# Convolution weights spread ahead of the low halves, and a gate/up loop with its high and low products grouped

## The chip, the cores and the metric

One core of one Trainium2 chip. The metric is the device time of one execution in microseconds, as the median of several runs; less is better.

## The reference

Two transformer blocks on 256 tokens of width 1024, all in float32. What matters here is the feed-forward network, which occurs several times, and the convolution branch of the first mixer:

```python
def _swiglu(x, wg, wu, wd):
    return (jax.nn.silu(x @ wg) * (x @ wu)) @ wd      # 1024 -> 2816 -> 1024

def _conv_module(u, gate, w, b, ln_g, ln_b):          # 512 channels, 31 taps, causal
    a = u * jax.nn.sigmoid(gate)
    y = lax.conv_general_dilated(a, w..., feature_group_count=CONV_CH) + b
    ...                                               # layer norm and silu over channels

def _mixer_even(h, w_in, ...):
    z = h @ w_in                                      # u, gate, q, k, v
    a_out = _conv_module(u, gate, ...)
    b_out = _swa_sinks(q, k, v, sinks)
    return jnp.concatenate([a_out, b_out], axis=-1) @ w_out
```

## The kernel before

Weights stream from HBM in pieces of 128 x 2048 floats through a ring of three slots. ScalarE rounds each piece to a high half (`w_hi`, L653), VectorE subtracts it to get the low half (`w_lo`, L1014), and TensorE multiplies high by high, high by low and low by high, which keeps float32 accuracy. In the gate/up loop `xt` holds the activations' high and low halves side by side, so one product of 512 columns with `w_hi` does two of the three and one of 256 columns with `w_lo` the third; two pieces make a chunk, and a down product of one piece follows. In the first mixer the projection chunks a0, a1, q0 and kv run on TensorE in this order. Half of the convolution's channels go by 31 taps on VectorE (14 after a0, 17 after a1), the other half by TensorE (`conv_late`) with weights that VectorE has spread into `conv_stand` (L1227 of the profile), after small transposes at the head of a0. TensorE begins a1 only when `conv_stand` is made. Each engine works through its own list in program order, so a statement's place in VectorE's list sets what it waits behind.

Of the kernel before, what the change touches and what calls it, by code (L numbers as in the profile page):

```python
# [29 lines left out]
ALU = mybir.AluOpType  # L30
# [3 lines left out]
P = 128  # L34
S = 256
T = S // P
D = 1024
KB = D // P
# [29 lines left out]
N_CONST = 30  # L68
# [3 lines left out]
TURNS = 8  # L72
PE_CB = 2
# [89 lines left out]
def program(nc, A, out):  # L163
# [5 lines left out]
    with ExitStack() as ctx:  # L169
# [9 lines left out]
        w_lo = [sb(f"w_lo{i}", [P, PIECE], F32R) for i in range(RING)]  # L179
# [4 lines left out]
        xt_hi, xt_lo = xt[:, :, 0:S], xt[:, :, S:2 * S]  # L184
# [48 lines left out]
        conv_stand = vt[:, :, :].rearrange("p t n -> p (t n)").rearrange("p (g n) -> p g n", n=32)  # L233
# [7 lines left out]
        by_32 = sb("by_32", [P, 32])  # L241
# [29 lines left out]
        ps = ctx.enter_context(nc.psum_tensor("ps", [P, 8, 512], F32))  # L271
# [5 lines left out]
        GU_LAST, GU_LOOP = (4, 5), 4  # L277
# [7 lines left out]
        hi_made = sem("hi_made")  # L285
# [8 lines left out]
        consts_made = sem("consts_made")  # L294
# [29 lines left out]
        by_32_made = sem("by_32_made")  # L324
        lf_step = sem("lf_step")
        conv_turned = sem("conv_turned")
        a_made = sem("a_made")
        conv_ready = sem("conv_ready")
        conv_stands = sem("conv_stands")
# [668 lines left out]
        def _(dve):  # L998
# [209 lines left out]
            def proj(s):  # L1208
                m, form, what = s["mixer"], s["form"], s["what"]
                last = s["piece"] + s["n"] - 1  # L1210
                after = steps[steps.index(s) + 1]
                if after["kind"] == "again":
                    lo_upto(last + RING - 2)
                    turn(after, 0, 1)
                    lo_upto(last + RING - 1)
                    turn(after, 2, 3)
# [2 lines left out]
                    for u in range(AHEAD[m]):  # L1219
                        tops(m, u)  # L1220
                lo_upto(last + RING - (after["kind"] != "proj"))
                if what == "a0":
                    dve.wait_ge(consts_made, N_CONST)
                    dve.wait_ge(by_32_made, 1)
                    dve.wait_ge(conv_turned, 1)
                    n = 4 * PE_CB * TURNS
                    nc.vector.tensor_tensor(conv_stand, ps[:, 7, S:S + n].unsqueeze(2).to_broadcast([P, n, 32]),  # L1227
                                            by_32[:, :].unsqueeze(1).to_broadcast([P, n, 32]), ALU.mult)\
                        .then_inc(conv_stands, 1)
                if what[0] == "a":  # L1230
                    group = int(what[1])
                    dve.wait_ge(proj_read, s["chunk"] + 1)
# [6 lines left out]
                if form == "gates":  # L1239
# [3 lines left out]
                    for t in range(T):  # L1243
                        ins = nc.vector.tensor_tensor(z[:, t, :], z[:, t, :], z_bias[:, :], ALU.add)
# [7 lines left out]
                    if m == MLSTM:  # L1252
                        for part in range(3):
                            ins = nc.vector.tensor_copy(ig_rows[:, :, :, 8 * part:8 * part + 4], by_pair(z, 0, 8))
                        for sign in range(2):
                            ins = nc.vector.memset(lf_rows[:, :, :, 24 * sign:24 * sign + 8], 0.0)
# [4 lines left out]
                    for t in range(T):  # L1261
                        ins = nc.vector.scalar_tensor_tensor(
                            out=lf_rows[:, t, :, 24:24 + n_f // 2], in0=by_pair(z, f0, n_f)[:, t], scalar=0.0,
                            in1=by_pair(z_ln, f0, n_f)[:, t], op0=ALU.min, op1=ALU.subtract)
# [236 lines left out]
            for s in steps:  # L1501
                k = s["kind"]
# [20 lines left out]
        def _(pe):  # L1523
# [19 lines left out]
            def split(p, more=0):  # L1543
                pe.wait_ge(lo_made, p + 1 + more)
# [61 lines left out]
            def ffn(s):  # L1606
                f, p = s["index"], s["piece"]

                def gate_up(q, more=0, banks=None, between=lambda: None):

                    for half in range(2):
                        slot = (q + half) % RING
                        split(q + half, more)
                        for k in range(4):
                            kb = 4 * half + k
                            col = [slice(512 * k + b * P, 512 * k + (b + 1) * P) for b in range(4)]
                            if banks:
                                ins = threes([(ps[:, banks[b // 2], (b % 2) * S:(b % 2 + 1) * S],  # L1620
                                               xt_hi[:, kb, :], xt_lo[:, kb, :], w_hi[slot][:, col[b]],
                                               w_lo[slot][:, col[b]], (kb, b % 2) == (0, 0),
                                               (kb, b % 2) == (KB - 1, 1)) for b in (0, 2, 1, 3)], stands="w")
                                continue
                            for b in range(4):
                                nc.tensor.matmul(ps[:, GU_LOOP + b, :], w_hi[slot][:, col[b]], xt[:, kb, :],  # L1626
                                                 start=kb == 0, stop=False)
                            for b in range(4):
                                ins = nc.tensor.matmul(ps[:, GU_LOOP + b, 0:S], w_lo[slot][:, col[b]],  # L1629
                                                       xt_hi[:, kb, :], start=False, stop=kb == KB - 1)  # L1630
                        ins.then_inc(piece_used, 1)
                        if half == 0:
                            between()

                def down_block(q, k, t, odd, start=False, stop=False):

                    h = (slice(None), k, slice(t * P, (t + 1) * P))
                    col = [slice(k * D + n * 512, k * D + (n + 1) * 512) for n in range(2)]
                    return threes([(ps[:, 2 * t + n, :], ht_hi[odd][h], ht_lo[odd][h], w_hi[q % RING][:, col[n]],
                                    w_lo[q % RING][:, col[n]], start and k == 0, stop and k == 1)  # L1640
                                   for n in range(2)])

                def down(chunk, q, odd, more=0, start=False):
                    pe.wait_ge(ht_lo_made, f * NC + chunk + 1)
                    split(q, more)
                    for k in range(2):
                        for t in range(T):
                            ins = down_block(q, k, t, odd, start)
                    ins.then_inc(piece_used, 1)

                def step(c, q, odd, more=0):

                    pe.wait_ge(up_scaled, (NC - 1) * f + c - 1)
                    gate_up(q, more)
                    down(c - 1, q + 2, 1 - odd, more)

                def rows_between():

                    pe.wait_ge(hid_made, (NC + 1) * f + T)
                    for k in range(2):  # L1660
                        for t in range(T):
                            ins = nc.tensor.transpose(ps[:, HT_BANK, k * S + t * P:k * S + (t + 1) * P],
                                                      hid[:, t, k * P:(k + 1) * P], ident[:, :])
                    ins.then_inc(ht_turned, 1)
                    pe.wait_ge(r_diag_made, f + 1)
                    for t in range(T):
                        ins = nc.tensor.matmul(ps[:, R_BANK, t * P:(t + 1) * P], ones[:, :], r_diag[:, t, :],
                                               start=True, stop=True)
                    ins.then_inc(r_row_turned, 1)

                if f == 0:
                    pe.wait_ge(consts_made, N_ONES)
                first_product(s, GU_BANKS[0], True)
                gate_up(p + 2, banks=GU_BANKS[1], between=rows_between)
                pe.wait_ge(r_row_made, f + 1)
                down(0, p + 4, 0, start=True)
                with pe.Fori(2, NC - 1, 2) as c:
                    step(c, p + 5, 0, 3 * (c - 2))
                    step(c + 1, p + 5, 1, 3 * (c - 1))

                q = p + 3 * NC - 2
                pe.wait_ge(up_scaled, (NC - 1) * f + NC - 2)
                gate_up(q - 2, banks=GU_LAST)
                pe.wait_ge(ht_lo_made, f * NC + NC - 1)
                split(q)
                down_block(q, 0, 0, 1)
                down_block(q, 1, 0, 1)
                down_block(q, 0, 1, 1)  # L1690
                pe.wait_ge(ht_lo_made, f * NC + NC)
                split(q + 1)
                down_block(q + 1, 0, 0, 0)
                down_block(q + 1, 1, 0, 0, stop=True).then_inc(y_tile0, 1)
                down_block(q, 1, 1, 1).then_inc(piece_used, 1)
                down_block(q + 1, 0, 1, 0)
                down_block(q + 1, 1, 1, 0, stop=True).then_inc(piece_used, 1)
# [278 lines left out]
            for s in steps:  # L1976
                k = s["kind"]
# [40 lines left out]
```

## Time and profile before

| what | value |
|---|---|
| median of 3 runs | 1679.24 us (1676.64 to 1679.41) |
| profiled execution: its own time, its span | 1678.89 us, 1677.1 us |
| granted TensorE clock, mean | 0.984 |
| busy: TensorE, its weight loads | 1585.1 us (95%), 1372.1 us (82%) |
| busy: VectorE, ScalarE, GpSimd | 1033.6 us (62%), 817.8 us (49%), 52.3 us (3%) |
| chain that ended last: TensorE, VectorE, ScalarE | 86%, 6%, 5% |
| matmuls of L1626 (high, 512 columns) | 1536, busy 418.2 us |
| matmuls of L1629 (low, 256 columns) | 1536, busy 244.1 us |

The span is that of the profiled execution on the chip; a share is busy time over the span. The chain is followed back from the last instruction, at each step to what released it.

### The profile page before, as it was taken

To read this page: it belongs to the slowest core of one execution; us is meant where nothing else is said; L and a number is where in the kernel's file an instruction comes from. 1 tells how busy PE (TensorE), PEld (TensorE's weight loads), DVE (VectorE), ACT (ScalarE), POOL (GpSimd) and SP (SyncE) were. 2 spreads that over 40 slices of the span, in tenths; PEclk is the share of its full clock that TensorE was granted. 3 is DMA by queue.
4 is the path that set the end of the run, shared out by engine and by line. 5 is a ranking of instruction groups with operands and counts; after the bars stand their busy time and mean duration, and the time that the engine had idled before them with its cause. 6 is when DMAs were issued, how large, how long until landed. Compare 5 with 4: busy or idle time off the path is not lost.

```text
span 1677.1 us, 24291 instructions
## 1 busy us (share of the span) xinstructions
PE 1585.1 (95%) x9500; PEld 1372.1 (82%) x9500; DVE 1033.6 (62%) x1191; ACT 817.8 (49%) x969; POOL 52.3 (3%) x86
## 2 busy tenths in 40 slices
PE   7999878899999999999899998989999989799998
PEld 6888777688888888779688887877888879688887
DVE  6566667566667566654566666656666664565665
ACT  4444525554446444544554445544544454644443
POOL 7000002000000000000000000000000000000000
PEclk9999979999999999999999999999999999999999
DMA  8565534365556565455265564545565655155652
GB/s 262 182 201 176 185 114 126 101 201 178 198 180 199 176 202 176 171 176 156 72 209 184 175 207 153 166 136 176 179 203 176 204 178 181 33 178 177 202 175 95
DMA packets 197894, 285.96 MB, mean 171 GB/s; under 512 B 9169, under 2 KB 149520, under 8 KB 197824
## 3 DMA queue, kind: packets, MB, share of 16 engines
q1 hardware_dynamic: 193488, 271.09, 49.6%
q0 software_dynamic: 4192, 13.36, 2.5%
q8 instruction: 50, 0.82, 0.2%
q10 hardware_dynamic: 144, 0.52, 0.1%
q14 instruction: 20, 0.16, 0.0%
HBM read 282.84 MB, written 1.05 MB: 169 GB/s over the span
## 4 chain that ended last, share of the span: by engine, by line
PE 86%; DVE 6%; ACT 5%; issue 2%; DMA 1%; DVEq 0%; POOL 0%; ACTq 0%; POOLq 0%
PE ps L1540 41%; PE ps L1626 21%; PE ps L1629 11%; PE ps L1530 5%; PE ps L1584 3%; DVE w_lo L1014 2%; PE ps L1560 1%; ACT w_hi L653 1%; PE ps L1858 1%; DVE shared L1454 1%; DVE xn L1036 1%; ACT shared L884 1%; PE ps L1829 1%; DMA gain<-in_norm_g_dram 1%; ACT shared L891 1%
## 5 line engine op out<-in xcount | busy, mean ns | idle before, releaser
L1014 DVE TENSOR_TENSOR w_lo<-raw,w_hi 128x2048 fp32r<-128x2048 f32 x257 | 587.9, 2292 | 389.6 <-ACT w_hi L653 389.6
L653 ACT CAST w_hi<-raw 128x2048 fp32r<-128x2048 f32 x257 | 488.7, 1906 | 119.9 <-PE ps L1540 54.6
L1626 PE MATMUL ps<-xt,w_hi 128*128 128x512 f32 x1536 | 418.2, 394 | 0.0
L1626 PEld LDWEIGHTS ps<-xt,w_hi 128*128 128x128 f32 x1536 | 265.9, 189 | 38.2
L1629 PEld LDWEIGHTS ps<-xt,w_lo 128*128 128x128 f32 x1536 | 235.5, 189 | 32.4
L1629 PE MATMUL ps<-xt,w_lo 128*128 128x256 f32 x1536 | 244.1, 281 | 0.0
L1540 PE MATMUL ps<-xt,w_hi 128*128 128x256 f32 x1600 | 229.9, 287 | 9.6 <-DVE vt L1227 7.7
L1540 PEld LDWEIGHTS ps<-xt,w_hi 128*128 128x128 f32 x1600 | 210.0, 194 | 13.3 <-issue 7.9
L1540 PE MATMUL ps<-w_hi,ht_hi 128*128 128x512 f32 x528 | 163.9, 391 | 0.0
L1540 PE MATMUL ps<-w_lo,ht_hi 128*128 128x512 f32 x528 | 163.2, 390 | 0.0
L1540 PE MATMUL ps<-w_hi,ht_lo 128*128 128x512 f32 x528 | 163.2, 390 | 0.0
L757 ACT COPY xn<-ps 128x1024 f32<-128x1024 f32 x48 | 48.7, 1014 | 177.0 <-PE ps L1629 177.0
L1540 PE MATMUL ps<-xt,w_lo 128*128 128x256 f32 x800 | 130.5, 285 | 0.0
L1151 DVE TENSOR_TENSOR shared<-ps,xn 128x512 f32<-128x512 f32 x96 | 61.9, 686 | 90.5 <-ACT xn L757 90.5
L751 ACT CAST ht_hi<-shared 128x512 fp32r<-128x512 f32 x60 | 37.2, 620 | 164.5 <-DVE shared L1161 164.5
L1540 PEld LDWEIGHTS ps<-w_hi,ht_lo 128*128 128x128 f32 x528 | 99.1, 188 | 21.9
L1540 PEld LDWEIGHTS ps<-w_lo,ht_hi 128*128 128x128 f32 x528 | 99.1, 188 | 21.2
L1540 PEld LDWEIGHTS ps<-xt,w_lo 128*128 128x128 f32 x800 | 111.9, 194 | 0.0
L759 ACT ACTIVATE shared<-shared 128x512 f32<-128x512 f32 x60 | 38.0, 633 | 145.2 <-DVE shared L1155 95.2
L1540 PEld LDWEIGHTS ps<-w_hi,ht_hi 128*128 128x128 f32 x528 | 95.0, 188 | 16.5
L1530 PE MATMUL ps<-w_hi,xt 128*128 128x512 f32 (+1 forms) x288 | 85.6, 380 | 5.6 <-DVE xt L1481 2.0
L1584 PE MATMUL ps<-w_hi,xt 128*128 128x512 f32 x288 | 78.8, 412 | 4.9 <-issue 2.9
(220 smaller groups left out, 1362.3 us busy)
## 6 DMA issues: line engine op xcount, KB each, us to landing
raw<-in_ffn_w_gate_dram SPq DMA_DIRECT2D x132, 512.0 KB, 4.0
raw<-in_ffn_w_up_dram SPq DMA_DIRECT2D x132, 512.0 KB, 5.0
raw<-in_ffn_w_down_dram SPq DMA_DIRECT2D x132, 512.0 KB, 4.2
raw<-in_fox_w_in_dram SPq DMA_DIRECT2D x24, 512.0 KB, 4.5
raw<-in_a_w_in_dram SPq DMA_DIRECT2D x24, 512.0 KB, 4.5
raw<-in_w_kv_dram SPq DMA_DIRECT2D x16, 512.0 KB, 4.9
raw<-in_ab_w_in_dram SPq DMA_DIRECT2D x14, 512.0 KB, 4.8
gain<-in_norm_g_dram POOLq DMA_DIRECT2D x12, 512.0 KB, 4.0
```

Of the source, the lines that this page charges most:

```text
L653: nc.scalar.copy(w_hi[slot][:, :], raw[slot][:, :]).then_inc(hi_made, 1)
L751: nc.scalar.copy(dst[:, :, :], src).then_inc(ht_hi_made, 1)
L757: nc.scalar.copy(gu_part, ps[:, GU_LOOP:GU_LOOP + 4, S:2 * S]).then_inc(gu_copied, 1)
L759: nc.scalar.activation(sg[:, :, :], sg[:, :, :], ACT.Silu).then_inc(silu_made, 1)
L884: done = nc.scalar.activation(prob[u % 3][:, e, cols], src, ACT.Exp, bias=ntop[:, h + e, q:q + 1], **sums)
L1014: nc.vector.tensor_tensor(w_lo[slot][:, :], raw[slot][:, :], w_hi[slot][:, :].bitcast(F32), ALU.subtract).then_inc(lo_made, 1)
L1151: nc.vector.tensor_tensor(dst[:, :, :], ps[:, two, 0:S], gu_part[:, 2 * n:2 * n + 2, :], ALU.add).then_inc(gu_summed, 1)
L1530: ins = nc.tensor.matmul(o, a, b, start=start and n == 0, stop=stop and n == 2)
L1540: ins = nc.tensor.matmul(o, a, b, start=start and n == 0, stop=stop and n == 2)
L1584: ins = nc.tensor.matmul(o, x_blocks(4 * half + k, t)[part], w[:, 512 * k:512 * (k + 1)], start=start and k == 0, stop=stop and k == 3)
L1626: nc.tensor.matmul(ps[:, GU_LOOP + b, :], w_hi[slot][:, col[b]], xt[:, kb, :], start=kb == 0, stop=False)
L1629: ins = nc.tensor.matmul(ps[:, GU_LOOP + b, 0:S], w_lo[slot][:, col[b]], xt_hi[:, kb, :], start=False, stop=kb == KB - 1)
```

## The change

VectorE's spread of the convolution weights is moved from behind the low halves of chunk a0 to the head of that chunk, and waits for ScalarE's copy of the other columns (`conv_ready`) instead of TensorE's transposes (`conv_turned`). In the gate/up loop (`banks` is None) TensorE waits for the high half of a piece, does its 16 high products, waits for the low half, and does its 16 low products; before, it waited for the low half first and did four high and four low products in turn.

```diff
 # VectorE, proj(s)
                 after = steps[steps.index(s) + 1]
+                if what == "a0":
+                    dve.wait_ge(consts_made, N_CONST)
+                    dve.wait_ge(by_32_made, 1)
+                    dve.wait_ge(conv_ready, 1)
+                    n = 4 * PE_CB * TURNS
+                    nc.vector.tensor_tensor(conv_stand, ps[:, 7, S:S + n]..., by_32[:, :]..., ALU.mult)\
+                        .then_inc(conv_stands, 1)
...
                 lo_upto(last + RING - (after["kind"] != "proj"))
-                if what == "a0":
-                    dve.wait_ge(consts_made, N_CONST)
-                    dve.wait_ge(by_32_made, 1)
-                    dve.wait_ge(conv_turned, 1)
-                    n = 4 * PE_CB * TURNS
-                    nc.vector.tensor_tensor(conv_stand, ps[:, 7, S:S + n]..., by_32[:, :]..., ALU.mult)\
-                        .then_inc(conv_stands, 1)
 # TensorE, ffn(s), gate_up
                     for half in range(2):
                         slot = (q + half) % RING
-                        split(q + half, more)
+                        if banks:
+                            split(q + half, more)
+                        else:
+                            pe.wait_ge(hi_made, q + half + 1 + more)
                         for k in range(4):
...
                             for b in range(4):
                                 nc.tensor.matmul(ps[:, GU_LOOP + b, :], w_hi[slot][:, col[b]], xt[:, kb, :],
                                                  start=kb == 0, stop=False)
-                            for b in range(4):
-                                ins = nc.tensor.matmul(ps[:, GU_LOOP + b, 0:S], w_lo[slot][:, col[b]],
-                                                       xt_hi[:, kb, :], start=False, stop=kb == KB - 1)
+                        if not banks:
+                            split(q + half, more)
+                            for k, b in itertools.product(range(4), range(4)):
+                                kb = 4 * half + k
+                                col = slice(512 * k + b * P, 512 * k + (b + 1) * P)
+                                ins = nc.tensor.matmul(ps[:, GU_LOOP + b, 0:S], w_lo[slot][:, col], xt_hi[:, kb, :],
+                                                       start=False, stop=kb == KB - 1)
                         ins.then_inc(piece_used, 1)
```

## Rows read from the trace of the kernel before

**Rows 1.** Timeline, first mixer: start, length, engine, line, output<-inputs, count, [idle<-releaser].

```profile
227.61 2.29 DVE L1014 TENSOR_TENSOR w_lo<-raw,w_hi 128x2048 fp32r<-128x2048 f32 x1 [10.13 <-ACT w_hi L653]
...
234.28 2.29 DVE L1014 TENSOR_TENSOR w_lo<-raw,w_hi 128x2048 fp32r<-128x2048 f32 x1 [4.38 <-ACT w_hi L653]
236.49 2.28 DVE L1227 TENSOR_TENSOR vt<-ps,by 128x2048 f32<-128x2048 f32 x1
...
239.03 2.05 PE L1540 MATMUL ps<-xt,w_hi 128*128 128x256 f32 x8 [7.69 <-DVE vt L1227]
...
240.88 1.05 PE L1540 MATMUL ps<-xt,w_lo 128*128 128x256 f32 x4
...
256.93 2.29 DVE L1014 TENSOR_TENSOR w_lo<-raw,w_hi 128x2048 fp32r<-128x2048 f32 x1 [4.29 <-ACT w_hi L653]
```

**Rows 2.** Timeline, TensorE: products of 256 columns, and one chunk's gate/up.

```profile
258.15 1.12 PE L1540 MATMUL ps<-xt,w_hi 128*128 128x256 f32 x8
259.12 0.64 PE L1540 MATMUL ps<-xt,w_lo 128*128 128x256 f32 x4
...
649.25 1.07 PE L1626 MATMUL ps<-xt,w_hi 128*128 128x512 f32 x4
...
660.46 0.63 PE L1540 MATMUL ps<-w_hi,ht_hi 128*128 128x512 f32 x2
```

More of the change, by code:

```diff
@@ L1211, in proj @@
                 after = steps[steps.index(s) + 1]
+                if what == "a0":
[3 more added lines that the diff above has]
+                    n = 4 * PE_CB * TURNS
+                    nc.vector.tensor_tensor(conv_stand, ps[:, 7, S:S + n].unsqueeze(2).to_broadcast([P, n, 32]),
+                                            by_32[:, :].unsqueeze(1).to_broadcast([P, n, 32]), ALU.mult)\
+                        .then_inc(conv_stands, 1)
                 if after["kind"] == "again":
@@ L1221, in proj @@
                 lo_upto(last + RING - (after["kind"] != "proj"))
-                if what == "a0":
-                    dve.wait_ge(consts_made, N_CONST)
-                    dve.wait_ge(by_32_made, 1)
-                    dve.wait_ge(conv_turned, 1)
-                    n = 4 * PE_CB * TURNS
-                    nc.vector.tensor_tensor(conv_stand, ps[:, 7, S:S + n].unsqueeze(2).to_broadcast([P, n, 32]),
-                                            by_32[:, :].unsqueeze(1).to_broadcast([P, n, 32]), ALU.mult)\
-                        .then_inc(conv_stands, 1)
                 if what[0] == "a":
```

## The prediction

> Most of the span is TensorE work back to back, so time is won only where TensorE stands idle, or by a shorter matmul stream. The change acts in both places.
>
> **The spread.** TensorE waits 7.69 us at the start of chunk a1 (a1 and q0 are the second and third projection chunks) for VectorE's spread (L1227, 2.28 us), and its first twelve matmuls then run slow, 1.85 us for eight where 0.97 is usual [rows 1, 2]. The spread stands behind a low half that only starts at 234.28, while VectorE idles 10.13 us before 227.61 [rows 1]. Moved up, it falls into that idle time. Chunk a1 then starts near 231.3. Not all of it is kept: VectorE still has the low half that ends at 236.57, then 26 taps (11 us), and only then the low half that q0's second piece needs, ready near 250.4 where TensorE would want it at 248.7. That is a new wait of about 1.7 us. VectorE's own chain gains the 2.2 us of the spread, and the wait of 4.29 us for a high half at 256.93, as TensorE frees that slot earlier [rows 1]. The taps of chunk a1 thus end about 6.4 us earlier, and TensorE's projections about 7.7 us earlier; the smaller one is passed on: -6.4 us.
>
> **The loop.** TensorE waits nowhere in it for a low half, so the later wait buys nothing. Eight groups of 4 high and 4 low products take 11.21 us, 1.401 each. 256-column products alone start 0.12 us apart (eight in 0.97 us) [rows 2]. At that pitch four high ones cost 0.92, and regrouping leaves the sum as it is; slightly less may come from fewer changes between the two widths. I put in -1 us.
>
> Sum: 1679.2 - 6.4 - 1.0 = 1671.8 us.
>
> The strongest way to slower: sixteen low products in a row, each hiding a weight load behind only 256 columns, run 10 ns longer each, over 1,536 of them +15.4 us, which gives 1688 us.
>
> Predicted 1671.8 us, range 1666.5 to 1676.0; faster 0.86, within 0.2% 0.10, slower 0.04.

## The result, and the profile after

| | before | after |
|---|---|---|
| median | 1679.33 us (1676.64 to 1679.63, 4 runs) | 1668.18 us (1668.14 to 1668.44, 4 runs) |
| ratio | | 0.9937, 95% interval 0.9920 to 0.9955 |
| span of the profiled execution | 1677.1 us | 1666.4 us |
| gate/up of one loop chunk, mean of 48 | 11.200 us | 11.106 us |
| TensorE's wait ahead of chunk a1 | 7.69 us | none |

The kernel is 11.2 us faster. Both halves of the change show in the trace. First the page of the kernel after: the first lines, the two loop groups and the projections' high products (group: count, busy us, mean ns, then idle before it).

```profile
span 1666.4 us, 24291 instructions
...
PE 1581.8 (95%) x9500; PEld 1375.2 (83%) x9500; DVE 1033.7 (62%) x1191; ACT 817.7 (49%) x969; POOL 52.1 (3%) x86
...
L1629 PE MATMUL ps<-xt,w_hi 128*128 128x512 f32 x1536 | 365.1, 390 | 0.0
...
L1540 PE MATMUL ps<-xt,w_hi 128*128 128x256 f32 x1600 | 229.0, 286 | 3.8 <-DVE w_lo L1014 3.3
...
L1636 PE MATMUL ps<-xt,w_lo 128*128 128x256 f32 x1536 | 199.2, 283 | 0.0
```

The drop of the two loop groups (418.2 to 365.1 us, 244.1 to 199.2 us) must not be read as time saved. Matmuls overlap: one lasts 390 ns in the record while the next starts about 227 ns later, and where groups of different lines alternate, the overlap is counted twice. TensorE's own busy time fell by 3.3 us only. What counts is the distance from start to start.

The timeline of the first mixer after, in answer to [rows 1]:

```profile
216.90 2.29 DVE L1217 TENSOR_TENSOR vt<-ps,by 128x2048 f32<-128x2048 f32 x1 [0.24 <-ACT conv_cols L796]
225.83 2.29 DVE L1014 TENSOR_TENSOR w_lo<-raw,w_hi 128x2048 fp32r<-128x2048 f32 x1 [6.64 <-ACT w_hi L653]
232.51 2.29 DVE L1014 TENSOR_TENSOR w_lo<-raw,w_hi 128x2048 fp32r<-128x2048 f32 x1 [4.39 <-ACT w_hi L653]
...
236.10 10.38 DVE L1203 SCALAR_TENSOR_TENSOR mx<-a_pad,conv_cols,mx 128x256 f32<-128x256 f32 x26
246.40 4.49 DVE L1014 TENSOR_TENSOR w_lo<-raw,w_hi 128x2048 fp32r<-128x2048 f32 x2
250.80 0.68 DVE L1235 TENSOR_TENSOR mx<-mx 128x512 f32<-128x512 f32 x1
```

TensorE in the same stretch:

```profile
229.41 1.12 PE L1540 MATMUL ps<-xt,w_hi 128*128 128x256 f32 x8
...
246.21 0.64 PE L1540 MATMUL ps<-xt,w_lo 128*128 128x256 f32 x4
248.74 1.21 PE L1540 MATMUL ps<-xt,w_hi 128*128 128x256 f32 x8 [1.89 <-DVE w_lo L1014]
249.79 0.64 PE L1540 MATMUL ps<-xt,w_lo 128*128 128x256 f32 x4
250.27 1.87 PE L1540 MATMUL ps<-xt,w_hi 128*128 128x256 f32 x8
```

The spread now fills VectorE's idle time (L1217 at 216.90), and chunk a1 runs on behind a0 with no gap. The price stands at 248.74: q0's second piece waits 1.89 us for a low half that sits behind the 26 taps. The two low halves at 246.40 now stand side by side, where [rows 1] has VectorE waiting 4.29 us ahead of the second.

One gate/up and the start of the down product behind it, in answer to [rows 2]:

```profile
641.13 3.79 PE L1629 MATMUL ps<-xt,w_hi 128*128 128x512 f32 x16
644.76 2.08 PE L1636 MATMUL ps<-xt,w_lo 128*128 128x256 f32 x16
646.67 3.82 PE L1629 MATMUL ps<-xt,w_hi 128*128 128x512 f32 x16
650.33 2.08 PE L1636 MATMUL ps<-xt,w_lo 128*128 128x256 f32 x16
652.24 0.63 PE L1540 MATMUL ps<-w_hi,ht_hi 128*128 128x512 f32 x2
```

From 641.13 to 652.24 are 11.11 us, where [rows 2] has 11.21. Note the first wide group (3.79) against the second (3.82): the second follows narrow products, the first follows wide ones.

The starts of the single matmuls in the two traces, averaged over the 48 chunks, show what this is. Each number is ns from one start to the next, w for 512 columns and n for 256:

```
before, from the start of a chunk
  w 227 227 227 227 | n 113 119 120 120 | w 233 236 228 232 | n 118 119 117 117 | w 235 233 236 224 | ...
  32 w: 7412 ns    32 n: 3788 ns    gate/up: 11200 ns    down product behind it: 5487 ns
after
  w 227 x16 | n 113 119 then 120 x14 | w 233 236 228 232 231 then 227 x11 | n 113 119 then 120 x14
  32 w: 7281 ns    32 n: 3825 ns    gate/up: 11106 ns    down product behind it: 5468 ns
```

Behind a wide product the next one starts 227 ns later in a long row of wide ones, and 1 to 9 ns later still for the first four or five behind a long row of narrow ones. Before, almost every wide product was one of these; the exceptions are a chunk's first four and the 224 that ends every second group.

Putting the same point of the program side by side, the stretches from one loop to the next, tells where the 11 us are: eight chunks of a loop take 127.12 us instead of 128.01 (from the first start to the start of what follows the last gate/up), six loops, -5.33 us; the stretch with the first mixer takes 179.43 us instead of 185.16, -5.73 us; all other stretches together +0.4 us. The sum is the 10.7 us by which the span is shorter.

### The profile page after: what moved, and what is told of

The parts are those of the page before. It is cut to its first block, busy times and chain, and to the rows that moved or that the text cites. A ratio compares the mean times of both kernels' runs of the same rounds, so it can differ in the third digit from the quotient of the medians.

```text
span 1666.4 us, 24291 instructions
## 1 busy us (share of the span) xinstructions
PE 1581.8 (95%) x9500; PEld 1375.2 (83%) x9500; DVE 1033.7 (62%) x1191; ACT 817.7 (49%) x969; POOL 52.1 (3%) x86
## 4 chain that ended last, share of the span: by engine, by line
PE 86%; DVE 7%; ACT 5%; issue 2%; DMA 1%; DVEq 0%; POOL 0%; ACTq 0%; POOLq 0%
PE ps L1540 40%; PE ps L1629 21%; PE ps L1636 11%; PE ps L1530 6%; PE ps L1584 3%; DVE w_lo L1014 2%; PE ps L1560 2%; ACT w_hi L653 1%; PE ps L1865 1%; DVE shared L1454 1%; DVE xn L1036 1%; DVE mx L1203 1%; ACT shared L884 1%; PE ps L1836 1%; ACT shared L891 1%
## 5 line engine op out<-in xcount | busy, mean ns | idle before, releaser
L1629 PE MATMUL ps<-xt,w_hi 128*128 128x512 f32 x1536 | 365.1, 390 | 0.0
L1629 PEld LDWEIGHTS ps<-xt,w_hi 128*128 128x128 f32 x1536 | 285.3, 188 | 57.2
L1540 PEld LDWEIGHTS ps<-xt,w_hi 128*128 128x128 f32 x1600 | 209.1, 194 | 7.6 <-DVE w_lo L1014 6.1
L1636 PEld LDWEIGHTS ps<-xt,w_lo 128*128 128x128 f32 x1536 | 196.9, 191 | 7.5
L1636 PE MATMUL ps<-xt,w_lo 128*128 128x256 f32 x1536 | 199.2, 283 | 0.0
L1540 PE MATMUL ps<-xt,w_lo 128*128 128x256 f32 x800 | 130.0, 284 | 0.0
L1540 PEld LDWEIGHTS ps<-xt,w_lo 128*128 128x128 f32 x800 | 111.5, 193 | 0.0
```

What stands on the lines that cost most here:

```text
L1540: ins = nc.tensor.matmul(o, a, b, start=start and n == 0, stop=stop and n == 2)
```

## The experiments

Each run was timed side by side with the kernel before, whose median was 1680.57 us in the rounds of the first four and 1679.72 us in those of the last two. So the ratio counts more than the bare time; a ratio is turned into us with the 1679.33 us of the table above. "Stretches" are taken from the traces as just now.

**The spread alone.** The loop is put back.

```diff
-                        if banks:
-                            split(q + half, more)
-                        else:
-                            pe.wait_ge(hi_made, q + half + 1 + more)
+                        split(q + half, more)
...
-                        if not banks:
...
+                            for b in range(4):
+                                ins = nc.tensor.matmul(ps[:, GU_LOOP + b, 0:S], w_lo[slot][:, col[b]],
+                                                       xt_hi[:, kb, :], start=False, stop=kb == KB - 1)
```

> Only VectorE's spread is moved to the head of chunk a0; the gate/up loop is as before. Theory (two independent gains that add up: the spread gives the first mixer about 5.7 us, the loop's order the other 5.4): 1679.3 - 5.7 = 1673.6 us, with TensorE's 7.69 us wait gone. Rival (the spread's gain is what carries the whole result and the loop's order does nothing, as the matmul stream is only reordered): about 1668.2 us.

Measured: 1671.78 us (1669.77 to 1673.98), ratio 0.9957 (0.9943 to 0.9971), so 4.9 to 9.6 us faster. In the trace the mixer's stretch is 179.25 us (-5.91), the loops are 128.01 as before. The wait of 7.69 us is gone and the new one, 1.9 us, is the longest of this group in TensorE's waits (total, times, longest, in us):

```profile
PE ps L1540 <- DVE w_lo L1014: 3.6, 8, 1.9
```

The trace's 5.9 us lies within the measured interval. By the times alone this run and the whole change aren't clear of each other (their intervals overlap between 0.9943 and 0.9955); that the spread does not carry the whole result is shown by the loops, 128.01 us here and 127.12 with the whole change, and by the next run.

**The loop alone.** The spread is put back.

```diff
                 after = steps[steps.index(s) + 1]
-                if what == "a0":
...
-                    dve.wait_ge(conv_ready, 1)
...
                 lo_upto(last + RING - (after["kind"] != "proj"))
+                if what == "a0":
...
+                    dve.wait_ge(conv_turned, 1)
...
```

> Only the gate/up loop is changed (16 high products, then 16 low ones, the wait for the low half between them); the spread is as before. Theory (every return from 256-column products to 512-column ones costs about 19 ns, and there are 6 fewer of the 8 in each of 48 chunks): 1679.3 - 5.4 = 1673.9 us, one chunk's gate/up 11.106 us instead of 11.200. Rival (no effect of the order): 1679.3 us.

Measured: 1674.22 us (1673.5 to 1678.63), ratio 0.9978 (0.9965 to 0.9991), 1.5 to 5.9 us faster. Gate/up is 11.106 us, as with the whole change, six loops -5.33 us; the other stretches of this profiled execution are 0.6 us longer.

```profile
647.50 3.79 PE L1629 MATMUL ps<-xt,w_hi 128*128 128x512 f32 x16
651.13 2.08 PE L1636 MATMUL ps<-xt,w_lo 128*128 128x256 f32 x16
653.04 3.82 PE L1629 MATMUL ps<-xt,w_hi 128*128 128x512 f32 x16
656.69 2.08 PE L1636 MATMUL ps<-xt,w_lo 128*128 128x256 f32 x16
658.61 0.63 PE L1540 MATMUL ps<-w_hi,ht_hi 128*128 128x512 f32 x2
```

"The order does nothing" falls. The ratios' effects of the two halves (7.2 and 3.7 us) add up to 10.9, the whole change's is 10.6.

**The loop alone, with the early wait.** As the run before, but the wait for the low half stands ahead of the high products.

```diff
-                        if banks:
-                            split(q + half, more)
-                        else:
-                            pe.wait_ge(hi_made, q + half + 1 + more)
+                        split(q + half, more)
...
                         if not banks:
-                            split(q + half, more)
                             for k, b in itertools.product(range(4), range(4)):
```

> Only the loop's order is changed, the wait for the low half stays ahead of the high products. Theory (the order of widths matters, the place of the wait does not): equal to the loop change alone within 0.3 us, about 1673.9 us. Rival (the gain comes from waiting later for the low half, which lets TensorE start a piece earlier): back at 1679.3 us.

Measured: 1674.7 us (1672.87 to 1678.83), ratio 0.9976 (0.9964 to 0.9988); gate/up 11.106 us and a step of the loop 16.573 us, the same as with the late wait. The order brings the gain, the later wait nothing.

**Groups of eight.** Between before and after: 8 high, 8 low products.

```diff
-                            for b in range(4):
-                                ins = nc.tensor.matmul(ps[:, GU_LOOP + b, 0:S], w_lo[slot][:, col[b]],
...
+                            if k % 2:
+                                for j, b in itertools.product((k - 1, k), range(4)):
+                                    c = slice(512 * j + b * P, 512 * j + (b + 1) * P)
+                                    ins = nc.tensor.matmul(ps[:, GU_LOOP + b, 0:S], w_lo[slot][:, c],
...
```

> The loop takes 8 high and 8 low products in turn (before: 4 and 4; changed: 16 and 16), the wait as before, the spread as before. Theory (a fixed cost for each return from narrow to wide): 4 returns in a chunk instead of 8, 4 x 19 ns x 48 = 3.6 us saved, 1675.7 us. Rival (the gain needs all high products of a piece together, or comes from the place of the wait): 1679.3 us.

Measured: 1677.15 us (1674.04 to 1682.65), ratio 0.9983 (0.9970 to 0.9997). The interval, 0.5 to 5.0 us, holds the 3.6 expected, and the trace gives it sharply: gate/up 11.146 us, the down product 5.467 (before 5.487), six loops 127.44 us each, -3.4 us. The profiled execution as a whole is no shorter (span 1677.5 us): its other stretches, whose program is that of the kernel before, are 3.8 us longer, with the granted clock at its lower level for 69.7 us where the kernel before had 57.1.

```profile
646.60 1.98 PE L1626 MATMUL ps<-xt,w_hi 128*128 128x512 f32 x8
648.41 1.11 PE L1631 MATMUL ps<-xt,w_lo 128*128 128x256 f32 x8
649.37 2.00 PE L1626 MATMUL ps<-xt,w_hi 128*128 128x512 f32 x8
```

Gate/up and down product together take 16.573 us with two returns from narrow to wide in a chunk, 16.613 with four, 16.687 with eight: 20 and 18 ns for each further return.

**One and one.** The high and the low product of a block in turn.

```diff
                             for b in range(4):
                                 nc.tensor.matmul(ps[:, GU_LOOP + b, :], w_hi[slot][:, col[b]], xt[:, kb, :],
                                                  start=kb == 0, stop=False)
-                            for b in range(4):
                                 ins = nc.tensor.matmul(ps[:, GU_LOOP + b, 0:S], w_lo[slot][:, col[b]],
                                                        xt_hi[:, kb, :], start=False, stop=kb == KB - 1)
```

> The loop takes one high and one low product in turn, the wait and the spread as before. Theory (a fixed cost of 19 ns for each return from narrow to wide): 32 returns in a chunk instead of 8, so 24 x 19 ns = 0.46 us more for a chunk, gate/up 11.65 us instead of 11.20, 48 chunks 22 us, 1702 us. Rival (the cost is spread over the four or five wide products behind a narrow stretch, and a lone one pays only its own 6 ns, which the narrow product behind it, 7 ns shorter than the others, gives back): gate/up within 0.1 us of 11.2, 1680 us.

Measured: 1688.42 us (1684.56 to 1689.69), ratio 1.0049 (1.0031 to 1.0067). Gate/up is 11.290 us, within 0.1 of the 11.20 as the rival had it and far from 11.65; the rival's total of 1680 us missed, though.

```profile
49.83 0.40 PE L1626 MATMUL ps<-xt,w_hi 128*128 128x512 f32 x1
50.06 0.28 PE L1628 MATMUL ps<-xt,w_lo 128*128 128x256 f32 x1
50.18 0.40 PE L1626 MATMUL ps<-xt,w_hi 128*128 128x512 f32 x1
50.42 0.28 PE L1628 MATMUL ps<-xt,w_lo 128*128 128x256 f32 x1
```

The fixed price of 19 ns for each return falls: 30 more returns than with the whole change cost 220 ns (16.793 against 16.573 us), 7 ns each. Wide products are now 236 ns on average (9 more than 227), narrow ones 117 (3 less than 120). The loops account for 5.0 us of the 8.2 us loss. The other stretches of its trace are 5.7 us longer in sum, with TensorE's granted clock at the lower level for 74.5 us where the kernel before had 57.1.

**The spread moved, and VectorE's time kept.** The loop is as before; at the spread's old place VectorE multiplies the spread weights once more by the same 0/1 mask.

```diff
                 lo_upto(last + RING - (after["kind"] != "proj"))
+                if what == "a0":
+                    dve.wait_ge(conv_stands, 1)
+                    n = 4 * PE_CB * TURNS
+                    nc.vector.tensor_tensor(conv_stand, conv_stand,
+                                            by_32[:, :].unsqueeze(1).to_broadcast([P, n, 32]), ALU.mult)\
+                        .then_inc(conv_stands, 1)
...
                 pe.wait_ge(conv_spread, 16 * 4 * PHASES)
+                pe.wait_ge(conv_stands, 2)
```

> The spread is at the head of chunk a0, the loop as before, and VectorE does a second pass over the spread weights (a multiplication by the same 0/1 mask, 2.3 us, which changes nothing in them) at the spread's old place. Theory (part of the first mixer's gain comes through VectorE's own list, where 26 taps stand ahead of the low half that q0 needs): the mixer is about 2.2 us longer than with the spread moved alone, TensorE's wait in q0 grows from 1.9 to about 4.1 us, and 3.5 us of the gain are left. Rival (only TensorE's wait ahead of a1 counted, VectorE's load there is free): the mixer as with the spread moved alone.

Measured: 1676.23 us (1673.37 to 1680.32), ratio 0.9985 (0.9973 to 0.9998), 0.3 to 4.5 us faster where the spread moved alone gave 4.9 to 9.6. In the trace the mixer's stretch is 182.72 us, 3.5 longer than with the spread moved alone, and TensorE waits 4.09 us in q0:

```profile
253.59 1.25 PE L1546 MATMUL ps<-xt,w_hi 128*128 128x256 f32 x8 [4.09 <-DVE w_lo L1014]
```

Point by point it is clearer. Times in us from the start of the first loop's last gate/up product to the start of each part on TensorE (taps: their end on VectorE):

| | before | after | spread alone | spread moved, second pass |
|---|---|---|---|---|
| a0 | 42.93 | 42.91 | 42.92 | 42.92 |
| a1 | 64.74 | 55.93 | 55.82 | 57.26 |
| q0 | 78.11 | 67.45 | 67.34 | 68.78 |
| q0, second piece | 83.87 | 75.26 | 75.15 | 78.79 |
| kv | 89.63 | 82.59 | 82.50 | 86.14 |
| taps end | 99.01 | 91.47 | 91.36 | 95.01 |
| sums for the mean | 111.72 | 104.67 | 104.58 | 108.23 |
| sums for the variance | 120.31 | 114.49 | 114.39 | 118.04 |
| second loop | 185.28 | 179.55 | 179.37 | 182.84 |

Against the spread moved alone, the second pass costs 2.20 us at q0's second piece (3.64 - 1.44), and 2.03 of them are left at the second loop (3.47 - 1.44). So VectorE's list binds from there on, and its freed 2.2 us are part of the gain. The other 1.44 us arise in a0, ahead of the second pass, where the clock was at its lower level for 17.1 us in that execution and for 13.7 with the spread moved alone.

## Why the prediction was nearly right, and which term it mis-sized

The forecast was 1671.8 us (1666.5 to 1676.0); 1668.18 was measured. It had the direction and the mechanism of the larger gain, and it mis-sized the loop.

**Main cause of the result.** Two gains of about the same size, each of which is there without the other. Moving VectorE's spread of the convolution weights ahead of the low halves takes away TensorE's wait of 7.69 us ahead of projection chunk a1 and shortens the stretch of the first mixer by 5.7 us (with this half alone the kernel took 1671.78 us, ratio 0.9957). Grouping all high and all low products of a piece shortens each of 48 gate/up chunks from 11.200 to 11.106 us and the down product behind it by 0.019 us, 5.4 us in all (with this half alone 1674.22 us, ratio 0.9978).

**The step that failed: "regrouping leaves the sum as it is", with -1 us for fewer changes of width.** The term measured -5.3 us in the six loops, -5.4 with the down products behind them. Call the high products, of 512 columns, wide and the low ones, of 256, narrow. The forecast derived 0.92 us for four wide products from the mixed stream itself, took 0.23 us as the price of a wide product, and so had nothing to gain. A wide product among wide ones costs 0.227 us; 0.2316 was the average in the mixed stream, because the first four or five wide products behind a row of narrow ones are 1 to 9 ns slower, about 25 ns together, less some 7 ns for the first narrow one behind wide ones. The kernel before returned from narrow to wide eight times in a chunk, the one after does so twice. The dose shows it: groups of 4, 8 and 16 give 11.200, 11.146 and 11.106 us (with groups of eight and the spread at its old place the kernel took 1677.15 us, ratio 0.9983). The 0.227 could have been read beforehand in the trace of the kernel before: the last fifteen of a down product's 24 matmuls, wide ones all, start at this distance. The sum: 4.1 ns less for each of 1,536 wide products saves 6.3 us, 1.1 ns more for each of as many narrow ones costs 1.8, and the down products save 0.9: 5.4 us.

**"The later wait buys nothing": right.** With the new order and the wait for the low half ahead of everything the gate/up is 11.106 us again, the kernel 1674.7 against 1674.22 us.

**The strongest way to slower, narrow products that run 10 ns longer in a row of sixteen: it did not happen.** (Its 15.4 us on top of 1671.8 make 1687.2 us, where the forecast wrote 1688.) They start 120 ns apart in a long row, but for the first behind a wide product (113), and 118.4 on average in groups of four. The cost is 1.1 ns each.

**The spread: -6.4 us forecast, -5.7 in the trace; the waits came as reasoned, and luck is in the closeness.** The parts are read at the same points of the program; a0, a1, q0 and kv are the mixer's projection chunks in this order. TensorE's wait and the slow start behind it (1.85 us for eight matmuls where 0.97 is usual) are gone: q0 starts 10.7 us earlier, 1.1 of them from a0, where the granted clock was at half for 13.7 us in place of 17.1. These 1.1 us aren't the change's, as far as the runs show: with the spread moved and a second pass over it, the 17.1 us were back, and with the spread at its old place and groups of eight in the loop it was 13.7 us. Then 4.9 us are given back. The new wait for the low half behind the taps was forecast at 1.7 and is 1.89 us (2.05 with the slower restart). Two were not forecast, and both are the clock. Behind that wait TensorE's granted clock falls to half, so that q0's second piece takes 7.33 us in place of 5.76, 1.6 us more; so it was in all three profiled executions with the spread moved, and in none of the five without, where the piece took 5.76 us. And ahead of the sums for the variance another 1.2 us go, as the low stretch there is 6.8 us long instead of 3.4; with the spread at its old place and one high and one low product in turn the same 1.2 us went, so this loss isn't shown to come from the spread. The 1.1 us won and the 1.2 us lost nearly cancel, and that is chance. The kernel after by stretches (from and to, length, TensorE's busy time with its matmuls counted, granted clock, DMA share, GB/s):

```profile
246.00:249.00 3.00, 1.11 (x10) 1.00 0.00 0
249.00:255.00 6.00, 6.00 (x40) 0.72 0.81 180
255.00:263.00 8.00, 8.00 (x73) 1.00 0.97 260
276.00:284.00 8.00, 5.61 (x51) 1.00 0.01 2
284.00:291.00 7.00, 5.96 (x25) 0.53 0.00 0
```

Only two levels occur in these records, 0.5 and 1.0, that is 1.2 and 2.4 GHz, and the two falls here come behind 246 to 249 and 276 to 284, in which TensorE was busy for 1.11 of 3.00 and 5.61 of 8.00 us. The Trainium skill, TensorE: Matmul & The Clock Gate, section Part 1: The HAM clock gate, says that the throttled state is the default and activity releases it, and the trace agrees with its two levels. The wait of 1.89 us is thus paid for twice, as idleness and as 1.6 us of slower matmuls.

**The forecast of what would set the mixer's end, TensorE 7.7 us earlier and VectorE's taps 6.4, the smaller one passed on:** measured at that point are 7.0 and 7.5 us, both with the 1.1 us of a0 in them. So VectorE's taps moved by the forecast 6.4 (its two terms, 2.2 and 4.29, make 6.5), and TensorE by 5.9 in place of 7.7: the 1.6 us of half clock were the most of what the forecast missed, and the smaller one was TensorE's. That VectorE's list counts is shown all the same: with 2.3 us of extra work at the spread's old place q0's second piece started 2.2 us later than the later a0 of that execution explains, and 2.0 us of it were left at the end of the mixer.

**What stays open.** Why wide products behind narrow ones are slower for four or five matmuls isn't settled; no run changed the width of the weights or of the outputs alone. With one high and one low product in turn the extra is 9 ns on a wide product and -3 ns on a narrow one on average, 7 ns for each further return instead of 18 to 20, so it isn't a fixed price for a change of width. That kernel took 1688.42 us (ratio 1.0049, 8.2 us slower), of which its loops explain 5.0. And the place of the clock's low stretches moves from kernel to kernel and from execution to execution; the 0.4 us that the other stretches lost with the whole change can't be told from that.

## What to carry to other kernels

When a stream of matmuls mixes two sizes, take the price of each from a place where it stands alone long enough for the distance to settle (here the tenth in a row at the latest), not from the mixed stream, and multiply the difference by the count: 4 ns on 1,536 wide matmuls, with what the narrow ones gave back, were about half of this result. An instruction on which another engine waits belongs where its own engine is idle and ahead of anything that itself waits; then look for the next thing in that engine's list, as the relief is cut off there (here 26 taps ahead of a low half, which took back 1.9 us and, through the clock, 1.6 more). Busy sums of overlapping matmuls say nothing on time; compare starts.

## What the runs showed of the hardware

- Start to start in a long row, at the full clock, with a weight load of 128 columns for every matmul: 227 ns for 512 columns and 120 ns for 256. The 256 further columns thus cost 106.7 ns (226.7 less 120.0), one cycle of 2.4 GHz each; at that rate the columns alone would take 213.3 and 106.7 ns, an estimate, and the measured distances are about 13 ns above it in both cases. The Trainium skill, TensorE: Matmul & The Clock Gate, section Back-to-back issue gap, gives N / 2.4 + 2.5 ns at the full clock for a single matmul's gap, by which 512 columns would take 215.8 ns (an estimate), and says that in a stream with weight loads both operations set the distance. Here the measured 227 ns decides.
- Behind a row of eight or sixteen 256-column products the next 512-column ones start 233, 236, 228, 232 and 231 ns apart, then 227, within 1 ns the same in every one of 48 chunks. Behind rows of four it is 233, 236, 228, 232 and 235, 233, 236, 224 by turns, and with one and one in turn mostly 241, 236, 233.
- The eight kernels had the granted clock at its lower level for 46.9 us (spread moved, second pass) to 74.5 us (one high and one low product in turn) of their profiled executions; before it was 57.1, after 56.3. The stretches outside the loops, whose program was that of the kernel before in the runs with groups of eight and with one and one in turn, were 3.8 and 5.7 us longer there, with 69.7 and 74.5 us at the lower level: a few us from one execution to another are no sign of the change.
